# Bias tables in DRAM kept once or sixteen times, in a decoder layer step on eight cores

## What was changed

The two tables `e_scratch` and `o_scratch` in DRAM get 16 copies each. Each store writes all 16 copies, with one DMA whose source is the table broadcast over the copies. Of the 128 rows of a strip, rows 8m to 8m+7 are read from copy m. The order of GpSimd's work, the semaphores and the strips' contents stay as they are.

```diff
+STRIP_COPIES = 16
...
-            for t, name in ((g_tab, "g_scratch"), (e_tab, "e_scratch"), (o_tab, "o_scratch")):
-                pool.dma_start(A[name], t[:, :]).then_inc(tabs_stored, 16)
+            pool.dma_start(A["g_scratch"], g_tab[:, :]).then_inc(tabs_stored, 16)
+            for t, name, length in ((e_tab, "e_scratch", E_LEN), (o_tab, "o_scratch", O_LEN)):
+                copies = bass.AP(tensor=A[name].tensor, offset=0, ap=[[length, NH], [NH * length, STRIP_COPIES], [1, length]])
+                pool.dma_start(copies, t[:, :].unsqueeze(1).broadcast_to([NH, STRIP_COPIES, length])).then_inc(tabs_stored, 16)
 
             pool.wait_ge(tabs_stored, 48)
 
             def load_strip(head):
                 i = head % 2
                 for name, length, a, n in (("e_scratch", E_LEN, 0, E_STRIP), ("o_scratch", O_LEN, E_STRIP, O_STRIP)):
-                    pool.dma_start(strip[i][:, a:a + n], bass.AP(tensor=A[name].tensor, offset=head * length,
-                                                                 ap=[[1, P], [1, n]])).then_inc(strip_in[i], 16)
+                    rows = P // STRIP_COPIES
+                    src = bass.AP(tensor=A[name].tensor, offset=head * length,
+                                  ap=[[NH * length + rows, STRIP_COPIES], [1, rows], [1, n]])
+                    pool.dma_start(strip[i][:, a:a + n], src).then_inc(strip_in[i], 16)
...
-SCRATCH = {"g_scratch": (NH, GL), "e_scratch": (NH, E_LEN), "o_scratch": (NH, O_LEN)}
+SCRATCH = {"g_scratch": (NH, GL), "e_scratch": (STRIP_COPIES, NH, E_LEN), "o_scratch": (STRIP_COPIES, NH, O_LEN)}
```

## The program it belongs to

```python
def rel_bias(table, dist):                       # table: (32 buckets, 12 heads)
    return jnp.moveaxis(table[t5_bucket(dist)], -1, 0).astype(jnp.float32)
...
    for window, dil in ((128, 1), (512, 4), (2048, 16)):
        o, l = dilated_branch_prompt(qs, ks, vs, table, dil, window // dil)
        ...
    # in a branch, with sub_dist = steps + qi - kj and masks outside the window:
    bias = rel_bias(table, dilation * jnp.maximum(sub_dist, 0))
    s = jnp.einsum('gnqhd,gnkhd->gnhqk', qb, kk) * ATT_SCALE + bias[None, None]
...
def mixer_inputs(h, w_in):
    q, k, v, a, g = jnp.split(h @ w_in, ...)      # projections of the whole layer
```

## The kernel as it stood

| what | before |
|---|---|
| time, median of 3 runs | 430.67 us |
| the profiled execution's own time | 431.64 us |
| its span, slowest core (core 6) | 429.7 us |
| spans of the eight cores | 422.4 to 429.7 us |
| PE busy (matmuls) | 403.5 us, 94% |
| DVE / ACT / POOL busy | 190.6 / 129.4 / 148.4 us |
| share of PE in the chain that ended last | 70% |
| share of DMA in that chain | 13% |
| DMA, mean rate | 238 GB/s, 102.10 MB |

### Its profile

One profiled execution on the slowest core, in us unless ns is written; L12 is line 12 of the kernel. 1 busy time (PEld: TensorE's weight loads), 2 busy tenths in 40 slices (PEclk: granted clock), 3 DMA queues, 4 the chain that ended last, 5 costly groups with the idle time before them and its releaser, 6 DMA issues.

```text
span 429.7 us, 7806 instructions; the slowest of 8 cores (422.4 to 429.7 us)
## 1 busy us (share of the span) xinstructions
PE 403.5 (94%) x3095; PEld 376.8 (88%) x3095; DVE 190.6 (44%) x497; ACT 129.4 (30%) x251; POOL 148.4 (35%) x202
## 2 busy tenths in 40 slices
PE   7997899999999998879978999999999999999994
PEld 6997898989898987777876898799999999999993
DVE  2898333659697758870302315411333333320002
ACT  4952231234335434464313313432200000010000
POOL 7944467582837449255124300015000000001220
PEclk9999999999999999989996999999999999999998
DMA  7959999999999994978999959209999999899601
GB/s 193 334 196 204 259 201 307 213 294 216 257 230 203 188 152 137 327 318 249 282 332 327 361 178 320 108 13 290 272 282 284 281 283 287 284 290 279 220 0 52
DMA packets 22171, 102.10 MB, mean 238 GB/s; under 512 B 4732, under 2 KB 7512, under 8 KB 13836
## 3 DMA queue, kind: packets, MB, share of 16 engines
q1 hardware_dynamic: 18576, 85.71, 65.2%
q0 software_dynamic: 3392, 15.85, 16.9%
q10 hardware_dynamic: 168, 0.06, 0.1%
HBM read 91.90 MB, written 14.45 MB: 247 GB/s over the span
## 4 chain that ended last, share of the span: by engine, by line
PE 70%; DMA 13%; POOL 6%; DVE 5%; ACT 3%; issue 1%; SPq 1%; DVEq 0%; ACTq 0%; POOLq 0%
PE bank L739 28%; PE bank L723 20%; PE bank L1040 9%; PE bank L882 6%; DMA raw<-w_dram 6%; DMA out_vcs_dram<-vs 4%; DVE yc L1431 3%; PE bank L804 2%; POOL w_lo L392 2%; POOL f_tab L559 2%; PE bank L823 1%; DMA o_scratch_dram<-o_tab 1%; POOL g_tab L564 1%; ACT w_hi L1056 1%; PE bank L812 1%
## 5 line engine op out<-in xcount | busy, mean ns | idle before, releaser
L739 PEld LDWEIGHTS bank<-xn,raw 128*128 128x128 f32 x832 | 96.5, 190 | 1.0 <-issue 1.0
L739 PE MATMUL bank<-xn,raw 128*128 128x136 f32 x832 | 96.8, 279 | 0.6 <-issue 0.6
L723 PE MATMUL bank<-h,w_hi 128*128 128x356 f32 (+1 forms) x384 | 79.4, 324 | 3.4 <-DVE k_new L1357 1.3
L685 POOL TENSOR_SCALAR xn<-xT,vec 128x136 f32<-128x136 f32 x24 | 18.1, 753 | 186.1 <-DVEq L1544 186.0
L723 PEld LDWEIGHTS bank<-h,w_hi 128*128 128x128 f32 x384 | 63.9, 188 | 5.5 <-issue 2.7
L392 POOL TENSOR_TENSOR w_lo<-raw,w_hi 128x1024 fp32r<-128x1024 f32 x18 | 44.7, 2483 | 61.6 <-ACT w_hi L1056 61.5
L1056 ACT ACTIVATE w_hi<-raw 128x1024 fp32r<-128x1024 f32 x30 | 31.4, 1053 | 59.4 <-PE bank L723 24.3
L723 PE MATMUL bank<-h,w_lo 128*128 128x356 f32 (+1 forms) x192 | 48.7, 321 | 0.0
L739 PE MATMUL bank<-mixT,raw 128*128 128x136 f32 x352 | 41.9, 280 | 1.0 <-issue 0.9
L739 PEld LDWEIGHTS bank<-mixT,raw 128*128 128x128 f32 x352 | 41.3, 190 | 1.5 <-issue 1.1
L1040 PE MATMUL bank<-gated,raw 128*128 128x136 f32 x352 | 40.9, 279 | 0.0
(11 more groups left out here) (203 smaller groups left out, 539.8 us busy)
## 6 DMA issues: line engine op xcount, KB each, us to landing
raw<-w_dram SPq DMA_DIRECT2D x63, 1024.0 KB, 6.5
ks_T<-ks_dram POOLq DMA_DIRECT2D x5, 768.0 KB, 11.9
out_ks_dram<-ks_T SPq DMA_DIRECT2D x5, 768.0 KB, 9.9
vs<-vs_dram POOLq DMA_DIRECT2D x1, 3840.0 KB, 18.2
out_vcs_dram<-vs SPq DMA_DIRECT2D x5, 768.0 KB, 13.3
strip<-e_scratch_dram POOLq DMA_DIRECT2D x12, 256.0 KB, 8.7
x_all<-x_dram SPq DMA_DIRECT2D x8, 356.0 KB, 9.4
out_ck_dram<-ck_dram SPq DMA_DIRECT2D x3, 768.0 KB
```

What stands on the lines that cost most here:

```text
L685: pool.tensor_scalar(xn2[:, k, :], xT[:, k, :], vec[:, gain + k:gain + k + 1], None, ALU.mult)\
L723: last = pe.matmul(out[:, 0:cn], wt[i][:, w], rhs[:, kc, part, c0:c0 + cn], start=kc == 0 and m == 0, stop=kc == KC - 1 and m == 2)
L739: last = pe.matmul(out[:, 0:OT], w[:, kc * P:(kc + 1) * P], rhs[:, kc, 0:OT], start=kc == 0, stop=kc == KC - 1)
```

## On the chip

The edit cost 1.1% of the run time.

| what | before | after |
|---|---|---|
| time, median | 430.73 us | 440.07 us (434.30, 436.28, 443.87, 445.78) |
| ratio to before | | 1.0111, 95% interval 1.0077 to 1.0144 |
| the profiled execution's own time | 431.64 us | 436.28 us |
| its span, slowest core | 429.7 us (core 6) | 434.4 us (core 4) |
| spans of the eight cores | 422.4 to 429.7 us | 422.9 to 434.4 us |

In the runs at 443.87 and 445.78 us two cores of one die ran at a lower clock; they are left out of the ratio. The ratio puts the change at 430.7 x 0.0111 = 4.8 us.

A forecast was written before the change was run, and what follows sets the result against it. The prediction took TensorE to bound the kernel, its work unchanged. Stores at +3.1 us, a shorter weight load at -2 us and DMA time freed later at -1 us summed to about zero: 430.7 us, range 427.0 to 434.5.

The forecast's parts named there:

- the path goes from the stores over the scaled copy of x to a weight load and a low part: Chain of waits claimed from the table stores' end via GpSimd's scaled copy to the weight-slice low part TensorE waits for.
- The size of the store: e and o stores, ahead of the scaled copy: 675 KB more at 195 to 243 GB/s, adding 2.8 to 3.5 us.
- slower outcome: Stores from twelve partitions at a third of the rate: 9 us more before the weight load, nothing given back, 439.5 us.
- the shorter weight load gives back 2 us: Weight load of 12.90 us, sharing DMA engines with later strips: 1 to 3 us back, entered as -2 us.
- DMA time freed later gives back 1 us: Later in the kernel, DMA time freed by faster strip reads was entered in the sum as -1 us.
- the strips shorten by a quarter at most: Strip reads, 8.7 and 11.5 us from issue to landing: a quarter shorter at most; bytes, pieces and shifts stay.
- the small idle time of TensorE: TensorE idles 0.96 and 1.24 us in two stretches behind; even strips costing nothing would bring about 2 us there.
- the sum: Whole kernel: +3.1 us for stores, -2 us for the shorter weight load, -1 us for DMA time freed later: about zero.

## Review

### Why the prediction was wrong

The main cause of the measured slowdown (ratio 1.0111, 4.8 us) is the store of the sixteen copies. It reads 720 KB from 12 partitions of SBUF and took 12.3 us from its last issue to landing instead of 5.8 us, in front of everything that GpSimd and the weight loads do next. With as many bytes stored to the same places from 96 partitions, each read twice and not sixteen times, it took 6.9 us, and the kernel was 0.4% faster than before (ratio 0.9956, interval 0.9923 to 0.9988). The difference, 1.0111 - 0.9956 = 1.5% of the time, is what this way of storing costs against the other. Whether it is their number, their place or the repeated reading that makes the store slow, the runs don't separate, nor do they exclude the changed order of writing.

**That TensorE bounds the kernel, and that the path goes from the stores over the scaled copy of x to a weight load and a low part: right.** The chain of the slowest core after the change has the same pieces, and 5.5 us of delay arrive at TensorE through them. On other cores part of it arrived one step earlier: TensorE waited 0.9 to 4.9 us for a weight load itself on five of the eight, and on none before.

**The size of the store: wrong, and this is the step that failed.** The prediction divided 675 KB by the 195 to 243 GB/s that DMA reached around there and got 3.1 us. The measured addition is 12.30 - 5.78 = 6.5 us. The transfers that reached that rate there, weights and x, touch all 128 partitions; the store reads 12. It moved 737,280 bytes in 10.0 us, 74 GB/s; its packets took a median of 795 ns where the fastest took 196, and from 96 partitions the median was 196 ns. The prediction named this as its slower outcome, the stores from twelve partitions at a third of the rate, and gave it too little weight: a third of 195 to 243 GB/s is 65 to 81 GB/s, as measured. Its price was less right. It set 9 us more and nothing given back, which is 439.7 us and not the 439.5 us that it states; 6.5 us more were measured, and the weight load did give back 1.5 us.

**That the shorter weight load gives back 2 us: about right.** 12.90 became 11.39 us on the slowest cores, 1.5 us. It was to balance 3 us of store, and met 6.5.

**That DMA time freed later gives back 1 us: about 0.6 us seen.** The lag between the slowest cores shrank from 7.0 us to 4.65 us between 83 us and the end. Of that, 0.6 us lie in two waits for DMA. The other 1.8 us lie in a stretch of VectorE's convolution (11.76 to 9.98 us) and are chance: the other seven cores of the kernel before took 9.98 to 10.26 us for it. Without it, this pair of cores would lie some 6.5 us apart and not 4.7 us.

**That the strips shorten by a quarter at most: too small.** They land 25% and 31% sooner on the slowest cores, and 37% and 32% sooner in the medians of all eight; their 4,096-byte packets fall from a mean of 572 to 315 ns. With all strips read from one copy behind the long store, the kernel was slower still (ratio 1.0247), so the faster reads hid part of the store's cost. With small stores and reads spread over 16 places of an input, the ratio was 0.9967 (0.9934 to 1.0000), and with the same reads from one place 0.9976 (0.9928 to 1.0024). So with small stores the spreading is worth at most 0.7% of the time, as the small idle time of TensorE had said, and perhaps nothing.

**What the sum left out.** First, a wait can lower the clock: after 4.9 us of idleness TensorE was granted 0.50, the 1.2 GHz level, for about 3 us, and the slice behind the wait took 9.60 instead of 8.11 us. Shorter waits did so on some cores and not on others: 2.1 us on one core of the kernel before did, 2.3 us on one of the changed kernel didn't. Second, the cores had slack that the trace of one core hid. Before, the last store was issued between 20.5 and 23.6 us on the eight cores and GpSimd went on at 28.5 to 29.4 us on all. With the long store it goes on 12 to 13 us after the issue, whenever that was: the issues lay between 21.2 and 26.6 us in that execution, and GpSimd went on at 34.1 to 38.5 us. The metric is the slowest core, and four of the five cores that went on at 35.9 to 38.5 us had spans of 432.9 to 434.4 us and set it; the three that went on at 34.1 to 34.4 us took 422.9 to 426.8 us. The fifth, which went on at 37.4 us, took 429.8 us, so this isn't the whole spread.

### What to carry to other kernels

Price a transfer by the partitions that it touches and not by the rate of the big loads around it: here 12 partitions gave 74 GB/s with all 16 DMA engines at work, where 195 to 243 GB/s were reached before, and the sixteen copies multiplied exactly the slow part. If such a table must be copied, look for a way to have its rows on more partitions first. The run from 96 partitions shows the gain of that and not its price: most of its copies held mask values. When a wait gates two paths that meet again, look at both before moving one ahead. With the scaled copy of x moved ahead of GpSimd's wait for the stores, the weight loads started 9 us sooner with 16 copies and 3 us sooner with one, the first strips landed late (one took 16.32 us in the run with 16 copies), and the kernel before became 1.6% slower by the move alone.

### What was not expected of the hardware

- The rows of one strip are 128 overlapping reads, shifted by 4 bytes each. Read from one place of 2.5 KB in DRAM, their 4,096-byte packets had a mean of 444 to 572 ns and a median of 240 to 425 ns in four kernels; from 16 places a mean of 308 to 337 ns and a median of 175 to 194 ns in four kernels. The slowest were those from a table just written, read from one place without the long store (means of 571 and 572 ns).
- 16 DMA engines reading 12 partitions took 795 ns for a packet that takes 196 ns from 96 partitions; the other rows of the profile count those engines as busy (a DMA share of 1.04 at 123 GB/s), so a high share isn't a high rate.
